# Sharing the copies of v between ScalarE and VectorE in a retention mixer

### Which function is being tuned?

```python
x = x + g1 * 0.5 * SwiGLU_1(mod(rms(x)))
h = mod(rms(x))
q, k, v, g, u, a_r, a_p = split(h @ W_in)          # widths 1024 1024 2048 2048 1024 1024 1024
ret = retention_chunkwise(rope(q), rope(k), v)     # 4 heads, chunks of 128 tokens, a state per head
y_r = (silu(g) * head_group_norm(ret)) @ W_r
y_p = causal_multiscale_pool(u) @ W_p
x = x + g2 * ((sigmoid(a_r) * y_r + sigmoid(a_p) * y_p) @ W_out)
x = x + g3 * 0.5 * SwiGLU_2(mod(rms(x)))
out = rms(x)
# retention, per chunk:  o = (q k^T * decay) v + (q * decay) state
#                        state = decay * state + (k * decay)^T v
```

### What does the change do?

Every second block of v is copied by VectorE. The next tile's norm product stands behind the fifth block of v instead of the eighth; its root on ScalarE stands behind the 7th block instead of the 9th; its reciprocal on VectorE between the copies of blocks 8 and 10; the affines come one per block from the 10th block on. In each chunk but the last, one fill is moved from behind the scores of the next chunk to ahead of them.

```diff
@@ heads_out (TensorE)
                         if c == 0:
+                            evacuated("v", t, 14)
                             evacuated("v", t, 15)
@@ mixer (TensorE)
                     m.then_inc(full, 1)
+                    if nb == 1 and c == 0:
+                        norm_sum(late_norms("M", t)[0])
                 done_with(t, "in", 4 + nb, f)
-                if nb == 1:
-                    norm_sum(late_norms("M", t)[0])
...
                 if c < 3:
                     k_tokens(c + 1, "high")
+                project(*next(fill), bank="high")
+                if c < 3:
                     scores(c + 1, "high")
-                project(*next(fill), bank="high")
@@ mixer (ScalarE)
                 nb, c = i // 4, i % 4
-                e.wait_ge(full, f.full)
-                e.copy(out=v_tok[:, c, nb * 512:(nb + 1) * 512], in_=psf(f)).then_inc(free[f.bank], 1)
-                if i == 8:
+                if i % 2 == 0:
+                    e.wait_ge(full, f.full)
+                    e.copy(out=v_tok[:, c, nb * 512:(nb + 1) * 512], in_=psf(f)).then_inc(free[f.bank], 1)
+                if i == 6:
                     root(late)
-                if i >= 12:
-                    if late == (0, 2) and i == 12:
+                if i >= 9:
+                    if late == (0, 2) and i == 9:
                         e.wait_ge(s_mods, 5)
-                    affine(late, 2 * i - 24)
-                    affine(late, 2 * i - 23)
+                    affine(late, i - 9)
+            affine(late, 7)
@@ mixer (VectorE)
             rope(t, "q", 0)
             rope(t, "k", 1)
-            recip(late_norms("M", t)[0])
-            decayed_keys(0)
+            if t == 0:
+                for half in range(2):
+                    e.wait_ge(s_xs[3][half], 16 * 2)
+            for i in range(1, 16, 2):
+                f = ps["v", t, i]
+                nb, c = i // 4, i % 4
+                e.wait_ge(full, f.full)
+                e.tensor_copy(out=v_tok[:, c, nb * 512:(nb + 1) * 512], in_=psf(f)).then_inc(free[f.bank], 1)
+                if i == 7:
+                    recip(late_norms("M", t)[0])
+                if i == 11:
+                    decayed_keys(0)
```

### What did one profiled run look like?

One profiled execution on the slowest core, in us unless ns is written; L12 is line 12 of the kernel. 1 busy time (PEld: TensorE's weight loads), 2 busy tenths in 40 slices (PEclk: granted clock), 3 DMA queues, 4 the chain that ended last, 5 costly groups with the idle time before them and its releaser, 6 DMA issues.

```text
span 3614.2 us, 49331 instructions; the slowest of 8 cores (3606.4 to 3614.2 us)
## 1 busy us (share of the span) xinstructions
PE 3493.2 (97%) x16805; PEld 1602.9 (44%) x16805; DVE 1677.4 (46%) x2490; ACT 1049.8 (29%) x1594; POOL 645.4 (18%) x537
## 2 busy tenths in 40 slices
PE   2999999999999999999999999999999999999998
PEld 0444444444444444444444444444444444444443
DVE  5332463563246564655456455555533333333332
ACT  2221221312134051423415052341502222322331
POOL 1111020110132212223222222322201001110110
PEclk9999999999999999999999999999999999999999
DMA  9998979984563737556463734645254554555543
GB/s 228 198 177 210 196 197 225 178 258 165 169 208 120 227 105 216 163 157 198 126 218 101 225 136 153 199 131 206 111 198 148 189 201 164 197 194 188 204 158 131
DMA packets 135631, 647.97 MB, mean 179 GB/s; under 512 B 12000, under 2 KB 22368, under 8 KB 84064
## 3 DMA queue, kind: packets, MB, share of 16 engines
q1 hardware_dynamic: 104624, 588.73, 49.5%
q0 software_dynamic: 30768, 56.10, 12.0%
HBM read 644.26 MB, written 112.20 MB: 209 GB/s over the span
## 4 chain that ended last, share of the span: by engine, by line
PE 89%; DMA 4%; issue 2%; ACT 2%; DVE 1%; POOL 1%; SPq 0%; DVEq 0%; ACTq 0%; POOLq 0%
PE ps L436 31%; PE ps L511 20%; PE ps L445 16%; PE ps L626 6%; PE ps L583 5%; DMA arena<-ada_w 3%; PE ps L639 3%; PE ps L650 3%; PE ps L550 1%; PE ps L561 1%; POOL arena L1357 1%; PE ps L545 1%; PE ps L570 1%; DMA arena<-x 1%; ACT arena L979 1%
## 5 line engine op out<-in xcount | busy, mean ns | idle before, releaser
L436 PE MATMUL ps<-arena 128*128 128x512 bf16 x5632 | 1229.3, 381 | 44.4 <-DMA arena<-s 36.7
L436 PEld LDWEIGHTS ps<-arena 128*128 128x128 bf16 x5632 | 552.6, 98 | 717.3 <-issue 59.2
L511 PE MATMUL ps<-arena 128*128 128x512 bf16 x3584 | 807.4, 379 | 9.9 <-DVE arena L1228 4.1
L445 PE MATMUL ps<-arena 128*128 128x512 bf16 x2816 | 612.0, 379 | 0.0
L1090 DVE TENSOR_TENSOR arena<-arena,ps 128x512 bf16<-128x512 f32 x352 | 240.4, 685 | 714.4 <-PE ps L436 646.9
L511 PEld LDWEIGHTS ps<-arena 128*128 128x128 bf16 x3584 | 346.7, 98 | 423.4 <-issue 19.4
L1357 POOL TENSOR_TENSOR arena<-arena 128x512 f32<-128x512 f32 x184 | 250.1, 1385 | 1374.1 <-DVE arena L1032 1155.1
L858 ACT ACTIVATE arena<-ps 128x512 f32<-128x512 f32 x352 | 210.0, 597 | 832.6 <-PE ps L436 801.2
L445 PEld LDWEIGHTS ps<-arena 128*128 128x128 bf16 x2816 | 275.4, 98 | 332.3
L823 ACT ACTIVATE arena<-arena 128x512 f32<-128x512 f32 (+1 forms) x256 | 156.5, 625 | 853.7 <-DMA arena<-x_between 514.2
L1096 DVE SCALAR_TENSOR_TENSOR arena<-ps,arena 128x512 f32<-128x512 f32 x128 | 95.2, 744 | 329.2 <-PE ps L445 329.2
(11 more groups left out here) (81 smaller groups left out, 2308.1 us busy)
## 6 DMA issues: line engine op xcount, KB each, us to landing
arena<-s_in SPq DMA_DIRECT2D x144, 1024.0 KB, 5.8
arena<-s SPq DMA_DIRECT2D x132, 1024.0 KB, 6.2
arena<-s SPq DMA_DIRECT2D x96, 704.0 KB, 4.4
arena<-ada_w SPq DMA_DIRECT2D x72, 512.0 KB, 13.4
x_between<-arena SPq DMA_DIRECT2D x32, 1024.0 KB, 10.5
arena<-x_between SPq DMA_DIRECT2D x32, 1024.0 KB, 10.4
arena<-s_r SPq DMA_DIRECT2D x32, 1024.0 KB, 7.7
s<-ffn_w POOLq DMA_DIRECT2D x22, 1024.0 KB, 21.2
```

Of the source, the lines that this page charges most:

```text
L436: i = e.matmul(psf(f), lhsT=w[:, dc, c0:c0 + 128], rhs=hT[t % 2][:, dc, :], start=dc == 0, stop=dc == 7)
L445: i = e.matmul(psf(f), lhsT=w[:, s, :], rhs=hidden(s), start=s == 0, stop=s == NS - 1)
L511: m = e.matmul(psf(f), lhsT=held[name][:, dc, i % 4 * 128:(i % 4 + 1) * 128], rhs=h[:, dc, :], start=dc == 0, stop=dc == 7)
```

### How long did it take before?

| what | value |
|---|---|
| median of 3 runs | 3622.24 us (3620.01 to 3622.65) |
| the profiled execution | 3615.6 us |
| its span on the slowest core | 3614.2 us |
| TensorE busy | 3493.2 us, 97% of the span |
| VectorE busy | 1677.4 us, 46% |
| ScalarE busy | 1049.8 us, 29% |
| GpSimd busy | 645.4 us, 18% |
| mean share of the 16 DMA engines: q1 / q0 | 49.5% / 12.0% |
| granted TensorE clock, mean of a core | 0.996 to 0.997 of full |
| line 583 (v), TensorE | 1024 products, 224.9 us |
| line 937 (copies of v), ScalarE | 128 copies, 586 ns median |

### What happened to the run time?

The edit hardly moved the run time (-0.33%).

The kernel takes 3610.76 us (median of 9 runs, beside 3623.62 us for the kernel before); the ratio is 0.9967, with a 95% interval of 0.9953 to 0.998, so about 12 us less. A later comparison of the same two kernels gave 0.9957 (0.9942 to 0.9973). The ratios leave out the runs in which some cores had a lower granted clock all through (four of the nine on either side here), and the medians do not, so the ratios are what is compared.

A forecast was written before the change was run, and what follows sets the result against it. TensorE was taken as busy for 97% of the span, so only its idle waits in the eight mixers could be won: 7.4 + 3.2 + 3 less about 1.5 gives some 12 us, 0.33%: 3610 us, between 3604 and 3618.

The forecast's parts named there:

- a wait behind the state update: In the mixers, projections wait 4.1 us for VectorE's state update; moving scores a projection later should remove most, summed as 3 us.
- 1.5 us for losses: Deduction from the summed gains over the eight mixers: about 1.5 us; a norm overrun would cost some tenths per mixer.
- The 7.4 and 3.2 us behind ScalarE's copies: At the end of v, first retention products wait 7.4 us and projections 3.2 us for ScalarE's copies; both should go.
- three moves: In the stretch of v: half the copies on VectorE, reciprocal some 3.6 us earlier, affines one at a time; 7.4 + 3.2 us.
- The copies in themselves: Half of v's copies on VectorE, helping both engines keep pace with 1.75 us per block; no separate gain given.
- the wait for the gate: In the chunks, scores wait 7.1 us for ScalarE's gate to empty a bank; it stays and only changes its line.
- The norm's product fits behind the fifth block: In v, the block ends about 1260.6 and the last addition of squares at 1260.16: fits with 0.4 us to spare.
- The other side: Scores 1.7 us later in 24 chunks; 1 us each passed on loses 24 us, about 3634 us; slower given 0.04.

### Why the prediction came out right, and what it credited wrongly

The forecast was 3610 us, 12 us under the kernel before, within 3604 to 3618; measured were 3610.76 us and a ratio of 0.9967. That it fits so closely is in part luck: the sum had 3 us for a wait behind the state update, whose removal won nothing where it stood, and took off 1.5 us for losses that hardly came; and it did not have the lower clock that followed one of the waits and went with it.

The main cause of the gain is the earlier norm with the affines behind it, not the copies by VectorE. In the kernel before, the reciprocal of the next tile's norm began 18.6 us after the first product of v; GpSimd multiplies x with it, one piece in about 1.23 us, ScalarE's affines wait for these pieces, and the last copy of v stands behind six affines in ScalarE's queue. So TensorE waited 7.4 us for that copy at the first retention products and 3.2 us at projections. With the norm's product behind the fifth block instead of the eighth, the affines spread and nothing given to VectorE, the ratio was 0.997, and the eight stretches of v took 244.8 us, against 256.5 before and 244.9 with the whole change. With all moved but the copies, the eight mixers together took 1655.10 us; with the copies too, 1655.08. How much of it the spreading of the affines brings by itself is not shown.

- *The 7.4 and 3.2 us behind ScalarE's copies go.* Right in size: the stretch of v lost 11.7 us, of which about 0.8 us is a lower clock that the profiled core of the kernel before had behind its longest wait for a copy. The forecast gave them to three moves together, and there its credit was too wide: it took VectorE's share of the copies to be needed for both engines to keep pace. A copy of 0.59 us and an affine of 0.81 us make 1.40 us and fit in the 1.72 us from one block to the next.
- *The copies in themselves* were credited with a part of this, and are a smaller gain: with only them on VectorE the ratio was 0.9983. The last copy was then in time, but the affines still ended 33.56 us into the stretch, as before, and the first gates behind them made TensorE wait 4.0 us in the chunks of retention (0.7 us before; with the norm moved no such wait is listed). The late reciprocal had two prices, and this clears only the first.
- *The fill ahead of the scores keeps the wait for the gate and removes about 3 of 4.1 us behind the state update.* The first half was right (7.1 us before, 7.2 after). The second failed: with the fill alone moved the 4.1 us went, but 6.1 us came at the transposes, since VectorE was still late, and the six mixers with these waits won nothing. The fill won 1.1 us in the two other mixers, which the forecast did not have, and the time did not move measurably (0.9996, interval 0.9985 to 1.0007).
- *The norm's product fits behind the fifth block.* Right: the additions of squares ended 0.37 us before it began, and TensorE shows no wait there.
- *Less about 1.5 us for losses.* The traces show only 0.3 us more in the output products. On the profiled cores the mixers lost 14.2 us: 11.7 in the stretch of v and 2.8 in the chunks, less these 0.3. Of the 2.8 us, 0.6 are the lower clock, 1.1 the fill, and 0.6 a wait for a late gate in the first mixer, which goes with the norm moved alone; the rest is too small to place. On two cores of the kernel before that kept the full clock the mixers lost 13.0 us. The interval of the ratio, 7 to 17 us, does not tell 12 from 14.
- *The other side, the scores 1.7 us later and 24 us lost.* It did not come: after the change none of the 128 products of scaled scores and v waits.

### What carries over to other kernels?

When a copy is late on a busy-looking engine, read what stands ahead of it in that engine's order and what those instructions wait for; here it was a chain over four engines that started late, not the engine's load. Starting that chain three blocks earlier, with its affines spread, cleared both the late copy and the late gates, while taking the copy to another engine cleared one and left the other. Here a wait that was moved by reordering one engine, with the engine that it waits for as late as ever, showed up at the next instruction that needs that engine (4.1 us turned into 6.1 us). And what one core shows once may be common: read a stretch on all cores before calling a loss rare.

### What did the hardware show beyond that?

**A wait that also cost the clock, on most cores.** In the fifth mixer of the kernel before, TensorE stood idle for 2.81 to 2.82 us on each of the eight cores, waiting for a copy of v. On core 7, the profiled one:

```profile
1908.01 2.71 PE L511 MATMUL ps<-arena 128*128 128x512 bf16 x8 [2.82 <-ACT arena L937]
```

On six cores its granted clock then fell; on core 7 it was 0.61 of full from 1908.0 to 1912.3. On cores 5 and 6 of the same execution it stayed at 1.00. The windows view (stretch, length, busy time and count of PE, PEld, DVE, ACT and POOL, granted clock, DMA share, GB/s), for core 7 and, last, for core 5 behind the same wait:

```profile
1908.00:1912.30 4.30, 4.29 (x13) 1.64 (x14) 1.04 (x2) 2.92 (x4) 2.00 (x4) 0.61 0.77 215
1909.60:1911.60 2.00, 2.00 (x6) 0.76 (x5) 0.34 (x1) 1.05 (x2) 1.05 (x3) 0.50 0.86 205
...
1906.40:1910.70 4.30, 4.24 (x20) 1.97 (x21) 2.03 (x6) 3.36 (x4) 2.04 (x4) 1.00 0.33 139
```

In 4.3 us TensorE worked on 13 products in the first row and on 20 in the last. The stretch of v took 34.22 to 35.09 us on the six cores and 33.44 and 33.45 us on the two; on core 7 another 0.6 us fell into the chunks. So the lower clock cost some 1.35 to 1.65 us. With only the fill moved, a wait of 2.82 to 3.20 us stands there, and on four of eight cores the granted clock fell to 0.60 to 0.65 over 4.3 us. With the norm earlier, the longest wait there is 1.16 us and the clock of all cores stays at 1.00 behind it, so this loss went with the wait. The Trainium skill, page "TensorE: Matmul & The Clock Gate", section "What's actually happening", says that the clock has two levels, 1.2 and 2.4 GHz. The rows of 0.50 and 1.00 agree with the two levels, and a mean of 0.61 mixes both.

**Why VectorE is late in the third chunk.** The timeline after of the second mixer:

```profile
1339.54 1.95 POOL L1423 TENSOR_TENSOR arena<-arena 128x1054 f32<-128x1054 f32 x1
1340.10 1.94 DVE L1240 CAST arena<-arena 128x1024 bf16<-128x1024 f32 x1
...
1341.96 1.27 DVE L1231 SCALAR_TENSOR_TENSOR arena<-arena,ps 128x512 f32<-128x512 f32 x2
1343.16 0.68 DVE L1240 CAST arena<-arena 128x1024 bf16<-128x1024 f32 x1
...
1343.76 1.21 DVE L1177 TENSOR_TENSOR arena<-ps,arena 128x1024 bf16<-128x1024 bf16 x1
...
1345.22 0.61 PE L571 MATMUL ps<-arena 128*128 128x128 bf16 x8 [0.95 <-DVE arena L1177]
```

A cast that takes 0.68 us elsewhere takes 1.94 us when GpSimd's first pool sum began 0.56 us ahead of it, and ends 0.55 us after that sum. The state update and the scaling of the keys come 1.25 us later for it, and the transposes wait 0.95 us. Two more casts of this mixer, in its last chunk, begin with 0.68 and 1.87 us of a sum left and take 1.23 and 2.42 us; each time the cast ends 0.55 us behind the sum. The Trainium skill, page "SBUF — State Buffer", section "SBUF: two separate sides", says that GpSimd shares a pair of ports with VectorE instructions that have two SBUF inputs or run in a two-port mode, as an exclusive lock, and that the one that comes later is blocked for the whole of the other. The times agree with such a block; which mode the cast runs in, no view shows. The cast takes 1.94 us in all eight mixers and the wait follows in six; in the fourth and eighth, where no keys are scaled for the next chunk, it does not. No run took the sum away, so that the delay behind it is the cause of the 5.7 us is argued, not shown.
